# Hidden turns as placed 64-column matmuls inside the expert products, and four changes of order in earlier stages

## The edit

The halving of the gate moves from GpSimd to ScalarE, between the squares and the norm of the next tile; it makes -0.5 t - 0.5 there, and VectorE's product takes the sign back. In mixing step 3 the turn and the scaling of tile 4 go ahead of that step's other work on VectorE and ScalarE. Four of the early scores are placed elsewhere among the sample rows' attention. VectorE's copy of the second half of xT for expert step 1 goes ahead of the token numbers of step 2. In the expert steps, each turn becomes two matmuls against the identity, one for each 64 output partitions; the first two turns stand within the second half of up, the last two after the first of the four pieces of down.

```diff
@@ gpsimd, step of the mixing stage
-                        if s.exists():
-
-                            pool.wait_ge(S["tanh_done"], s.v + 1)
-                            settle(pool)
-                            pool.tensor_scalar(sig[:], sig[:], 0.5, 0.5, ALU.mult, ALU.add).then_inc(S["sig_done"], 1)
@@ scalar, step of the mixing stage
                             square(t)
+                        if s.exists():
+                            if s.v == 0:
+                                act.wait_ge(S["ident_set"], 4)
+                            act.wait_ge(S["tanh_done"], s.v + 1)
+                            settle(act)
+                            act.activation(sig[:], sig[:], ACT.Identity, bias=mhalf[:], scale=-0.5).then_inc(S["sig_done"], 1)
+                        if t.exists():
                             norm(t)
...
                             keep_kv(2 * (s.v - NT))
+                        if s.v == 3:
+                            gain_hT(s.at(1))
...
                             evac_hT(s.at(1), 1)
-                        elif s.v < 4:
+                        elif s.v < 3:
                             gain_hT(s.at(1))
@@ vector, mixing stage
+                    def turn_rows(x):
+                        if x.exists() and x.v >= TURNED:
+                            dve.wait_ge(S["xs_here"], 16 * QUADS * (x.v - TURNED + 1))
+                            need(dve, S["u_psum"], x.v - 1)
+                            settle(dve)
+                            turn_split(dve, hT[x.par], xs).then_inc(S["x_turned"], 1)
...
-                            dve.tensor_tensor(a_tok[s.par][:], psz[VAL][:], sig[:], ALU.mult).then_inc(S["a_done"], 1)
+                            dve.scalar_tensor_tensor(out=a_tok[s.par][:], in0=psz[VAL][:], scalar=-1.0, in1=sig[:],
+                                                     op0=ALU.mult, op1=ALU.mult).then_inc(S["a_done"], 1)
...
                             conv_sample(range(0, 14))
+                        if s.v == 3:
+                            turn_rows(s.at(1))
                         if s.exists():
                             dve.wait_ge(S["v_psum"], s.v + 1)
...
-                        x = s.at(1)
-                        if x.exists() and x.v >= TURNED:
-                            dve.wait_ge(S["xs_here"], 16 * QUADS * (x.v - TURNED + 1))
-                            need(dve, S["u_psum"], x.v - 1)
-                            settle(dve)
-                            turn_split(dve, hT[x.par], xs).then_inc(S["x_turned"], 1)
+                        if s.v != 3:
+                            turn_rows(s.at(1))
@@ tensor, attention of the sample rows
                     values(0)
+                    next_scores(11, 2)
                     values(1).then_inc(S["o_psum"], 1)
-                    next_scores(11, 1)
+                    next_scores(13, 1)
                     pe.wait_ge(S["o_done"], 2)
...
-                    next_scores(12, 4)
+                    next_scores(14, 2)
@@ vector, ahead of the expert steps
-                    tokens(fixed(2))
                     dve.wait_ge(S["s_psum"], NT - 1)
                     xT_out(fixed(1))
+                    tokens(fixed(2))
@@ tensor, turn_h
                         for k in (2 * m, 2 * m + 1):
-                            last = pe.transpose(psh_hi[:, k - 2, :] if m else psh[:, k, :], hb[:, P * k:P * k + P], ident[:])
+                            out = psh_hi[:, k - 2, :] if m else psh[:, k, :]
+                            pe.matmul(out[0:HALF, :], hb[:, P * k:P * k + HALF], ident[:], start=True, stop=True)
+                            last = pe.matmul(out[HALF:P, :], hb[:, P * k + HALF:P * k + P], ident[:], start=True, stop=True)
                         last.then_inc(T["h_turned"], 1)
@@ tensor, work
                             for k in range(KD):
+                                if m and k == 5:
+                                    turn_h(t, 0)
                                 last = both(ups[m], xT[t.par][:, k, :], base, 4096 + 512 * k + 256 * m, k == 0, k == KD - 1, 256)
                             last.then_inc(T["up_done" if m else "up_half"], 1)
-                        turn_h(t, 0)
-                        turn_h(t, 1)
                         pe.wait_ge(down_here, wanted)
                         need(pe, F["added"], 2 * t.v)
                         for k in range(2):
                             pe.wait_ge(T["hT_lo"], 2 * t.v + k + 1)
                             for n in range(2):
                                 both(psx[:, 512 * n:512 * n + 512], hT[:, k, :], base, 8192 + 1024 * k + 512 * n, k == 0, False)
+                            if k == 0:
+                                turn_h(t, 1)
```

## The program it belongs to

```python
def conformer_conv(a_in, a_gate, hist, conv_w, conv_b, ln_g, ln_b):
    a = a_in * jax.nn.sigmoid(a_gate)
    ...

def trunk_layer(x, ...):
    h = rms_norm(x, g_mix)
    z = h @ w_in
    a_in, a_gate, u, v = jnp.split(z, [D_CONV, 2 * D_CONV, 2 * D_CONV + D_SG], axis=-1)
    ...
    x = x + jnp.concatenate([a_out, b_out], axis=-1) @ w_out
    x = x + memory_attend(rms_norm(x, g_xattn), mem_k, mem_v, w_xq, w_xo)
    x = x + hier_moe(rms_norm(x, g_ffn), w_rg, b_rg, w_re, b_re, w_eg, w_eu, w_ed)

    # in hier_moe, for every block of rows sorted by expert
    def expert_block(args):
        xb, e = args
        return (jax.nn.silu(xb @ w_eg[e]) * (xb @ w_eu[e])) @ w_ed[e]
```

## Where the time went without the edit

| | |
|---|---|
| median of 3 runs | 2437.33 us (2435.41 to 2441.55) |
| the profiled execution's own time | 2436.17 us |
| its span | 2434.6 us |
| TensorE (PE) busy | 2337.8 us (96%), 10059 instructions |
| VectorE (DVE) | 1240.8 us (51%) |
| ScalarE (ACT) | 415.5 us (17%) |
| GpSimd (POOL) | 681.6 us (28%) |
| expert gate and up matmuls of one lane (L2280, r_pss) | 433.6 us, x1312 |
| expert down matmuls of one lane (L2280, r_psx) | 299.9 us, x656 |

### One profiled run, no edit

How to read it: one execution, slowest core, us unless ns; L and a number is a source line. 1 busy time by engine, 2 the same in 40 slices (tenths; PEclk the granted TensorE clock), 3 DMA queues, 4 the chain that set the end, 5 groups by cost and what they waited for, 6 DMA issues and landing times.

```text
span 2434.6 us, 32759 instructions
## 1 busy us (share of the span) xinstructions
PE 2337.8 (96%) x10059; PEld 1105.5 (45%) x10060; DVE 1240.8 (51%) x3211; ACT 415.5 (17%) x980; POOL 681.6 (28%) x834
## 2 busy tenths in 40 slices
PE   8999999999999999999999998999999999999997
PEld 4444444444444655444444443444444444444343
DVE  1697878878796212455555553334333333433332
ACT  2222212222111222111111111110110101101101
POOL 1223132222332000011111214344344443444342
PEclk9999999999999999999999999999999999999999
DMA  7423223232243327554444457846796469687884
GB/s 252 156 82 94 91 81 98 64 114 67 80 181 136 141 71 264 173 168 129 122 129 121 116 222 266 323 143 222 278 348 253 154 254 348 244 345 266 326 347 147
DMA packets 160581, 451.47 MB, mean 185 GB/s; under 512 B 33298, under 2 KB 81962, under 8 KB 151898
## 3 DMA queue, kind: packets, MB, share of 16 engines
q1 hardware_dynamic: 127378, 375.54, 44.3%
q0 software_dynamic: 32624, 74.15, 8.4%
q10 hardware_dynamic: 480, 0.55, 0.1%
HBM read 363.95 MB, written 100.58 MB: 191 GB/s over the span
## 4 chain that ended last, share of the span: by engine, by line
PE 54%; another core or an unknown queue 3%; DVE 1%; issue 1%; DMA 1%; ACT 0%; POOL 0%; POOLq 0%; SPq 0%; DVEq 0%; ACTq 0%
PE r_pss L2280 17%; PE r_psx L2280 12%; PE r_psx L2241 10%; PE r_pss L2221 8%; PE r_psk L2280 4%; PE r_psr L2253 1%; PE r_pss L2289 1%; DVE r_x1r L2051 1%; PE r_pss L2281 0%; PE r_psr L2289 0%; PE r_psx L2281 0%; PE r_pss L2324 0%; PE r_psk L2281 0%; DMA table_scratch<-r_val,r_slot 0%
## 5 line engine op out<-in xcount | busy, mean ns | idle before, releaser
L847 PE MATMUL a_psz<-W 128*128 128x512 f32 x1088 | 482.6, 598 | 4.8 <-ACT W L567 3.5
L2280 PE MATMUL r_pss<-W,r_h2T 128*64 x1312 | 433.6, 489 | 5.2 <-DVE r_h2T L2035 2.8
L2281 PE MATMUL r_pss<-W,r_h2T 128*64 128x256 f32 (+1 forms) x1312 | 433.6, 489 | 0.0
L662 DVE SCALAR_TENSOR_TENSOR yacc<-aext,pcol,yacc 128x256 f32<-128x256 f32 x928 | 376.8, 483 | 0.0
L847 PEld LDWEIGHTS a_psz<-W 128*128 128x128 f32 x1088 | 204.7, 192 | 245.7 <-issue 238.8
L2280 PE MATMUL r_psx<-W,r_x1r 128*64 x656 | 299.9, 611 | 2.6 <-issue 2.0
L2281 PE MATMUL r_psx<-W,r_x1r 128*64 128x512 f32 x656 | 300.0, 612 | 0.0
L2280 PEld LDWEIGHTS r_pss<-W,r_h2T 128*64 128x64 f32 x1312 | 180.4, 138 | 256.7 <-issue 216.7
L2241 PE MATMUL r_psx<-W 128*128 128x512 f32 x544 | 237.7, 595 | 2.6 <-PEq L123 1.4
L2221 PE MATMUL r_pss<-W,r_h2T 128*128 128x512 f32 x480 | 209.6, 594 | 0.0
L526 POOL TENSOR_TENSOR W<-W 128x512 f32<-128x512 f32 x34 | 125.6, 3697 | 274.5 <-ACT W L639 274.5
(11 more groups left out here) (359 smaller groups left out, 2572.9 us busy)
## 6 DMA issues: line engine op xcount, KB each, us to landing
W<-in_w_expert_gate SPq DMA_DIRECT2D x32, 2048.0 KB
W<-in_w_expert_up SPq DMA_DIRECT2D x32, 2048.0 KB
W<-in_w_expert_down SPq DMA_DIRECT2D x32, 2048.0 KB
W<-in_x_prompt SPq DMA_DIRECT2D x32, 512.0 KB, 4.4
x_scratch<-W SPq DMA_DIRECT2D x18, 512.0 KB, 3.0
r_x1r<-x_scratch SPq DMA_DIRECT2D x17, 512.0 KB, 4.5
x_scratch<-r_x SPq DMA_DIRECT2D x17, 512.0 KB, 5.3
h_scratch<-r_h SPq DMA_DIRECT2D x17, 512.0 KB, 2.6
```

The lines of the kernel that those rows point to most:

```text
L662: ins = dve.scalar_tensor_tensor(out=out, in0=src, scalar=w, in1=yacc[:, i, :], op0=ALU.mult, op1=ALU.add)
L847: last = pe.matmul(psz[bank][:], hT[t.par][:, k, :], w_in[bank][:, k, :], start=(k == 0), stop=(k == KD - 1))
L2280: pe.matmul(out[0:HALF, :], xt[:, 0:HALF], W[:, bass.ds(base + at, n)], start=start, stop=stop)
L2281: return pe.matmul(out[HALF:P, :], xt[:, HALF:P], W[:, at:at + n], start=start, stop=stop)
```

## Measured

Change in run time: +1.5%.

The changed kernel took 2477.59 us (median of 9 runs, 2465.13 to 2487.21) against 2438.22 us for the kernel before it (10 runs, 2435.41 to 2442.07): 1.0154 times as long, interval 1.0132 to 1.0175; by the medians 39 us slower. The profiled execution took 2476.30 us, its span is 2473.9 us.

The account below looks back on a forecast made before the run. TensorE, busy 96% of the span, sets the time. Hiding 30 us of waits and 15 of hand-over, less 17.6 for turns, nets about 27; 6 more elsewhere make 33 us: 2404 us, 2385 to 2427 in 8 of 10 cases.

Parts of the forecast that it names:

- That TensorE sets the time, and that the expert steps matter: Whole kernel: TensorE busy 96% of the span; in the expert stage it waits 20.3 us for VectorE, 17.6 for ScalarE.
- That a turn costs TensorE twice as much, 17.6 us in all: Expert steps: two 64-column matmuls in two passes make a turn 0.22 us instead of 0.11; 164 turns cost 17.6 more.
- That a quarter of down, 1.7 us, would hide 30 of the 37.9 us of waits: Expert steps: last two turns behind down's first quarter, about 1.7 us of TensorE work; 30 of 37.9 us of waits hidden.
- That the 64-column form costs only TensorE's time: Expert steps' turns: the only cost counted for the 64-column pairs was TensorE's work, 17.6 us over 164 turns.
- That some 15 us of hand-over would go: Expert steps, between up, turns and down: some 0.47 us hand-over in each of 41 steps, 19 us; 15 saved.
- The other side named, that the long waits are a stall of TensorE's own that moves, 2446 us: Expert steps, rival: long waits stay, turns cost 17.6 us, only 9 us goes: 2446 us; slower had chance 0.06.
- Mixing, early scores and xT, 6 us: Outside the turns: step 3's order saves about 2.4 us, xT most of 2.8, early scores 1; together 6 us.

## Review

### Why the prediction was wrong

The prediction was 33 us faster, 2404 us; the kernel became 39 us slower. The main cause: the 64-column matmuls with which the change turns the hidden rows make TensorE's semaphore increments (the signals that another engine waits for), which GpSimd's indirect gathers already hold back, later still. With everything else of the change kept and the turns made as 128x128 transposes in the same new places, the kernel took 2436.2 us instead of 2477.6; with the 64-column turns kept and the gathers replaced by plain DMAs of the same size (the choice of rows left out), no increment was late and it took 2376.1.

*That TensorE sets the time, and that the expert steps matter:* right. They account for +41.8 us; the rest gained 2.

*That a turn costs TensorE twice as much, 17.6 us in all:* right in size and not the loss. In the new places, transposes given twice (2436.5 us) and full-width two-pass matmuls (2441.5 us) cost TensorE as much, and the kernel took 0.3 and 5 us more than with single transposes by the medians, 7 and 10 by the ratios to the kernel before.

*That a quarter of down, 1.7 us, would hide 30 of the 37.9 us of waits:* this step failed. It took a wait to be as long as it was before, 1.87 us in the step looked at, without asking what made it. The wait was no work of VectorE's: its product takes 0.42 us. It was the increment of the up product, late by over 0.3 us in 17 of the 41 steps before, and in 11 of these by 1.7 to 1.9 us. Moving the turns doesn't cover this, even with transposes: in the new places TensorE waited 40.7 us around them, and the kernel took 0.9987 times as long as before, against 0.9973 with transposes left in the old place.

*That the 64-column form costs only TensorE's time:* its effect on the increments was put at nothing, without a reason, and it is what made the kernel slower. With this form the increment of the up product comes as much as 4.6 us late, the quarter of down can't cover that, and the waits grew to 63.8 us. Behind such idle stretches the granted clock also fell to 0.5: for 37.5 us within the expert steps, 28.0 before.

*That some 15 us of hand-over would go:* right where nothing is late. With plain DMAs for the gathers, the time from up over the turns to down that isn't a product's own, the turns' work included, summed from the starts of the matmuls over the 41 steps, is 38.0 us with the changed steps and 46.7 with the old ones; the kernels took 2376.1 and 2387.0 us. As the turns cost 17.6 us more, the hand-over that went is some 26 us, an estimate from these sums, and more than the 15. In the measured kernels the same sum is 112.7 us after and 81.2 before; another 9.6 us of waiting ahead of the second half of down bring the difference to 41.1 of the 41.8 us that the expert steps lost.

*The other side named, that the long waits are a stall of TensorE's own that moves, 2446 us:* nearest to what happened. The waits did stay, but they aren't TensorE's own (with plain DMAs for the gathers they are gone), and they grew.

*Mixing, early scores and xT, 6 us:* not refuted in sum and wrong in its parts. With the old expert steps and these parts alone the kernel took 0.9973 times as long as before (0.9955 to 0.9991), a gain of 2 to 11 us; the trace shows the expert steps starting 2.1 us sooner. Mixing lost 3 us: step 3's wait went from 3.5 to 1.8 us, but TensorE, which came to the convolution's results sooner, waited 3.9 us for them, as VectorE had them 0.8 us later than before. The early scores won the loss back, and the wait for xT went from 2.8 to 1.1 us.

What stays open: why the 64-column pairs lengthen the lateness. Neither their time, nor the two passes, nor the lack of a full-width instruction among them does it; 64 columns and the number of instructions remain. How the gathers hold an increment of another engine isn't shown either, nor whether the indirect form, their standing four in a row or the scattered rows that they read do it.

### What to carry to other kernels

A wait whose releaser ended long before it is not work to be covered: look at the semaphore's own record, find what else runs then, and take that away in one run before sizing any cover. Here that run, plain DMAs in place of indirect gathers, took 47 us off with the old expert steps (2433.6 to 2387.0) and 102 with the changed ones (2477.6 to 2376.1), where moving the turns was worth 12 at most (2489.3 to 2477.6, both with 64 columns). And a matmul that replaces a transpose is judged by the increments that hang on it too, not by its columns alone.

### What the runs showed of the hardware

- While GpSimd issues four indirect gathers (0.95 us each, 1.26 apart), TensorE's increments are held. With the changed kernel, nearly all of those of matmuls that end up to 1.0 us after the first gather's start come at once, nearly all that end between 1.0 and 6 us after it come late, at the latest 5.9 to 6.2 us after it, and some earlier, at about 1.6, 2.3, 3.0 or 4.5 us. With the gathers moved to another part of the step, the increment there was late instead, by 2.7 to 2.8 us in most steps. With plain DMAs for the gathers none was late, though three single indirect DMAs of about 1 us stayed in each step (100 increments within 3 us of their starts, the latest by 0.14 us).
- In that time transposes and full-width matmuls as turns let an increment out at one of the first chances (median lateness between 1 and 2 us from the first gather 0.4 us with transposes, 0.5 with full-width matmuls, of which there are 8, in the new places), 64-column pairs let it miss several (3.0 us). In the old place it is 0.02 us with transposes, in the kernel before, and 1.3 with the pairs. Of matmuls that end later than 3 us from the first gather, the increments come out at or near the end of that time with every form (medians of 2.2 to 2.6 us between 3 and 4 us in the new places).
- Changing between two-lane matmuls and full-width transposes costs TensorE some 0.1 us: from an up matmul to the next turn 0.32 us with transposes in place of 0.22 with 64-column pairs, and from the turn back to up 0.20 in place of 0.10. The Trainium skill, "TensorEngine Tiling (Array Packing)", section "Key Properties", says that a change of tiling mode drains the engine. The trace agrees in that the change costs time, 0.1 us here; that it goes into a drain no run here shows.
